# Expert stage in 512-column blocks, with one ring of weight units and every down tile split in three

### Which function is being tuned?

```python
gates, idx = lax.top_k(aff, cap)
xg = jax.vmap(lambda hb, ib: hb[ib])(h, idx)
a = jnp.einsum("becd,edf->becf", xg, w_gate)
u = jnp.einsum("becd,edf->becf", xg, w_up)
y = jnp.einsum("becf,efd->becd", jax.nn.silu(a) * u, w_down)
y = y * gates[..., None].astype(y.dtype)
return jax.vmap(lambda ib, yb: jnp.zeros((N, D), yb.dtype).at[ib.reshape(-1)].add(yb.reshape(-1, D)))(idx, y)
```

### What was edited?

The blocks are 512 columns wide: five of them and a last one of 192, whose hidden columns form two tiles of 96 rows for the down projection. Gate, up and down pieces are all "units" of up to 4096 elements per partition (2 MB), in one order: gate(n), up(n), down(n-1). There are six raw buffers and three for the high parts; the low part is written over the raw unit. A raw buffer is loaded again once TensorE has finished the unit that was in it (six units earlier), and a high buffer is rewritten once TensorE has finished the unit three earlier. All down tiles are now done as three fp32r matmuls. The high part of the tokens moves from VectorE to ScalarE, and ScalarE's silu of a block comes later in its order. In the core of the diff below, `counts` only corrects the semaphore's count for the unit that the first block has not.

```diff
-    FB = 384
-    NB = FF // FB
-    FL = FF - (NB - 1) * FB
-    wraw = at("wraw", [P, 4, DK, FL], 40)
-    we_hi = at("we_hi", [P, 2, DK, FL], 96, fp32r)
-    we_lo = at("we_lo", [P, 2, DK, FL], 124, fp32r)
-    wdn = at("wdn", [P, 2, 4, DM], 152)
+    FB = 512
+    NB = (FF + FB - 1) // FB
+    UN = 4096
+    RW, RH = 6, 3
+    wring = [at(f"wring{i}", [P, UN], 40 + 16 * i) for i in range(RW)]
+    lring = [at(f"lring{i}", [P, UN], 40 + 16 * i, fp32r) for i in range(RW)]
+    hring = [at(f"hring{i}", [P, UN], 136 + 16 * i, fp32r) for i in range(RH)]
+    xe_hi = at("xe_hi", [P, 2, DK, P], 20, fp32r)
+    xe_lo = at("xe_lo", [P, 2, DK, P], 28, fp32r)
     xg = at("xg", [P, DM], 184)
     xf = at("xf", [P, DK, P], 188)
-    xe_hi = at("xe_hi", [P, 2, DK, P], 192, fp32r)
-    xe_lo = at("xe_lo", [P, 2, DK, P], 200, fp32r)
-    sil = at("sil", [P, FL], 208)
-    hid = at("hid", [P, 2, FL], 209.75)
-    NS = 2
-    hidT = at("hidT", [P, 2, 4 - NS, P], 213.25)
-    hidT_hi = at("hidT_hi", [P, 2, NS, P], 215.25, fp32r)
-    hidT_lo = at("hidT_lo", [P, 2, NS, P], 221.25, fp32r)
-    wd_hi = at("wd_hi", [P, NS, DM], 20, fp32r)
-    wd_lo = at("wd_lo", [P, NS, DM], 28, fp32r)
-    yb = at("yb", [P, DM], 217.25)
+    sil = at("sil", [P, FB], 192)
+    hid = at("hid", [P, 2, FB], 194)
+    hidT_hi = at("hidT_hi", [P, 2, 4, P], 198, fp32r)
+    hidT_lo = at("hidT_lo", [P, 2, 4, P], 202, fp32r)
+    yb = at("yb", [P, DM], 206)
+    width = lambda b: FF - b * FB if b == NB - 1 else FB
+    tile_rows = lambda b: width(b) // 2 if b == NB - 1 else P
+    tiles = lambda b: width(b) // tile_rows(b)
+    halves = lambda n: 1
+    UNIT = [(kind, m, h) for n in range(PAIR) for kind, m in (("gate", n), ("up", n), ("down", n - 1))
+            for h in range(halves(m))]
+    UNITS = len(UNIT)
...
+        def load_gate_up(i, n, kind, h, u):
+            ee, b = BLOCKS[n]
+            w, kn = width(b), DK // halves(n)
+            need(sp, "w_ps", i * UNITS + (u - RW + 1))
+            sp.dma_start(wring[u % RW][:, 0:kn * w].rearrange("p (k c) -> p k c", c=w),
+                         t["w_" + kind][0, bass.ds(i * 2 + ee, 1), h * kn * P:(h + 1) * kn * P, b * FB:b * FB + w
+                                        ].squeeze(0).rearrange("(k p) c -> p k c", p=P)).then_inc(w_in[u % RW], 16)
...
-                    need(sp, "lo_ok", i * UNITS + (u - 3))
...
+        def gate_up(i, n, kind, h):
+            ee, b = BLOCKS[n]
+            w, kn, u = width(b), DK // halves(n), unit_at(kind, n, h)
+            if kind == "gate" and h == 0:
                 need(pe, "hid_ok", i * PAIR + (n - 1))
                 if b == 0:
                     pe.wait_ge(S["xe_ok"], i * 2 + (ee + 1))
-            for k in range(DK):
-                last = split3(pe, bank[2 * (n % 2) + m][:, 0:w], xe_hi[:, ee, k, :], xe_lo[:, ee, k, :],
-                              we_hi[:, m, k, 0:w], we_lo[:, m, k, 0:w], k == 0, k == DK - 1)
-            last.then_inc(S["gu_ps"], 1)
+            pe.wait_ge(S["lo_ok"], i * UNITS + (u + 1))
+            for k in range(kn):
+                kk = h * kn + k
+                last = split3(pe, bank[2 * (n % 2) + (kind == "up")][:, 0:w], xe_hi[:, ee, kk, :], xe_lo[:, ee, kk, :],
+                              hring[u % RH][:, k * w:(k + 1) * w], lring[u % RW][:, k * w:(k + 1) * w],
+                              kk == 0, kk == DK - 1)
+            last.then_inc(S["w_ps"], counts(i, u))
...
+        def down(i, n, b, h, u):
+            if h == 0:
+                pe.wait_ge(S["hlo_ok"], i * PAIR + (n + 1))
+                if b == 0:
+                    need(pe, "ye_ok", i * 2 + (1 if n >= NB else 0))
+            pe.wait_ge(S["lo_ok"], i * UNITS + (u + 1))
+            r, tn = tile_rows(b), tiles(b) // halves(n)
+            for jj in range(tn):
+                j = h * tn + jj
                 for half in (0, 1):
-                    first, final = b == 0 and j == 0, b == NB - 1 and j == len(chunks(b)) - 1
-                    cs = slice(half * 512, (half + 1) * 512)
-                    if j < NS:
-                        last = split3(pe, bank[6 + half][:, :], hidT_hi[:, n % 2, j, :], hidT_lo[:, n % 2, j, :],
-                                      wd_hi[:, j, cs], wd_lo[:, j, cs], first, final)
-                    else:
-                        last = pe.matmul(bank[6 + half][:, :], hidT[0:c, n % 2, j - NS, :], wdn[0:c, n % 2, j, cs],
-                                         start=first, stop=final)
-            last.then_inc(S["d_ps"], 1)
+                    cs = slice(jj * DM + half * 512, jj * DM + (half + 1) * 512)
+                    last = split3(pe, bank[6 + half][:, :], hidT_hi[0:r, n % 2, j, :], hidT_lo[0:r, n % 2, j, :],
+                                  hring[u % RH][0:r, cs], lring[u % RW][0:r, cs],
+                                  b == 0 and j == 0, b == NB - 1 and j == tiles(b) - 1)
+            last.then_inc(S["w_ps"], 1)
...
+        def high_unit(i, kind, n, u):
+            c, r = columns(kind, n), rows_of(kind, n)
+            landed(act, i, u)
+            need(act, "w_ps", i * UNITS + (u - RH + 1))
+            act.activation(hring[u % RH][0:r, 0:c], wring[u % RW][0:r, 0:c], ACT.Copy
+                           ).then_inc(S["hi_ok"], counts(i, u))
...
+                for kind in ("gate", "up"):
+                    for h in range(halves(n)):
+                        if before:
+                            high_unit(i, kind, n, unit_at(kind, n, h))
                 if before:
-                    high_unit(i, n, b, 0)
-                    gate_unit(i, n - 1, pb)
-                    high_unit(i, n, b, 1)
-                    high_down(i, n - 1)
+                    for h in range(halves(n - 1)):
+                        high_unit(i, "down", n - 1, unit_at("down", n - 1, h))
+                    hidden_out(i, n - 1, pb)
+                gate_unit(i, n, b)
                 if b in (3, 4):
                     token_out(i * 2 + (ee + 1), b - 3, bank[4 + (n - 2) % 2])
-                if before:
-                    hidden_out(i, n - 1, pb)
-        for m in (0, 1):
-            high_unit(0, 0, 0, m)
+                    if b == 4:
+                        token_high(i * 2 + (ee + 1), 1 - ee)
...
+        def low_unit(i, kind, n, u):
+            c, r = columns(kind, n), rows_of(kind, n)
             v.wait_ge(S["hi_ok"], i * UNITS + (u + 1))
-            v.tensor_tensor(we_lo[:, m, :, 0:w], wraw[:, u % 4, :, 0:w], we_hi[:, m, :, 0:w].bitcast(fp32),
-                            ALU.subtract).then_inc(S["lo_ok"], 1)
+            v.tensor_tensor(lring[u % RW][0:r, 0:c], wring[u % RW][0:r, 0:c], hring[u % RH][0:r, 0:c].bitcast(fp32),
+                            ALU.subtract).then_inc(S["lo_ok"], counts(i, u))
...
+                before = not (isinstance(i, int) and i == 0 and n == 0)
+                pb = BLOCKS[n - 1][1]
+                for kind in ("gate", "up"):
+                    for h in range(halves(n)):
+                        if before:
+                            low_unit(i, kind, n, unit_at(kind, n, h))
+                            if kind == "gate" and h == 0:
+                                hidden(i, n - 1, pb)
+                            if kind == "up" and h == 0 and b == 1 and not (isinstance(i, int) and i == 0 and ee == 0):
+                                result(i * 2 + (ee - 1), i, unit_at("down", n - 2, 0))
                 if b == 5:
-                    split_tokens(i * 2 + (ee + 1), 1 - ee)
-        for m in (0, 1):
-            low_unit(0, 0, 0, m)
-        split_tokens(0, 0)
+                    low_tokens(i * 2 + (ee + 1), 1 - ee)
+                if before:
+                    for h in range(halves(n - 1)):
+                        low_unit(i, "down", n - 1, unit_at("down", n - 1, h))
+                    low_hidden(i, n - 1, pb)
```

More of the change, by code:

```diff
@@ L475, in build @@
     xst = [sem(f"xst{i}") for i in range(2)]
-    wraw_in = [sem(f"wraw_in{i}") for i in range(4)]
-    wdn_in = [sem(f"wdn_in{i}") for i in range(2)]
+    w_in = wm_in + wh_in
+    w_base = [16 * MU // 3] * 3 + [16 * HC] * 3
     def over_out(eng, first, second):
@@ L500, in over_experts, with unit_at, last_of, columns @@
             body(i)
-    def down_in(eng, i, n):
-        if n < 0:
-            eng.wait_ge(wdn_in[1], i * (16 * DN_TOTAL[1]))
-        else:
-            eng.wait_ge(wdn_in[n % 2], i * (16 * DN_TOTAL[n % 2]) + 16 * DN_AT[n])
-    width = lambda b: FL if b == NB - 1 else FB
-    chunks = lambda b: [(j, min(P, width(b) - j * P)) for j in range((width(b) + P - 1) // P)]
+    width = lambda b: FF - b * FB if b == NB - 1 else FB
+    tile_rows = lambda b: width(b) // 2 if b == NB - 1 else P
+    tiles = lambda b: width(b) // tile_rows(b)
     BLOCKS = [(ee, b) for ee in (0, 1) for b in range(NB)]
     PAIR = len(BLOCKS)
[L513 to L519, removed]
+    halves = lambda n: 1
+    UNIT = [(kind, m, h) for n in range(PAIR) for kind, m in (("gate", n), ("up", n), ("down", n - 1))
```

(147 more changed lines are left out.)

35 lines of the change are left out of this document (5 added, 30 removed).

### Where does the old version spend its time?

One profiled execution on the slowest core, in us unless ns is written; L12 is line 12 of the kernel. 1 busy time (PEld: TensorE's weight loads), 2 busy tenths in 40 slices (PEclk: granted clock), 3 DMA queues, 4 the chain that ended last, 5 costly groups with the idle time before them and its releaser, 6 DMA issues.

```text
span 2600.0 us, 31570 instructions
## 1 busy us (share of the span) xinstructions
PE 2423.5 (93%) x11708; PEld 1940.1 (75%) x11708; DVE 1681.4 (65%) x1423; ACT 1340.8 (52%) x1503; POOL 374.4 (14%) x248
## 2 busy tenths in 40 slices
PE   7998899989998963999999999999999999999997
PEld 2547786456665853888888888888888888888886
DVE  5545545365554445777777776777777777777774
ACT  1313221136664332666666665665666666666663
POOL 0016400325553001010010010110110110110110
PEclk9999899989999976999999999999999999999998
DMA  7844311310001254999999999999999999999994
GB/s 262 298 146 134 98 49 52 116 35 1 0 1 49 100 193 143 331 354 358 369 357 348 368 359 336 374 354 346 375 352 347 374 352 345 377 352 345 376 353 158
DMA packets 355881, 652.49 MB, mean 251 GB/s; under 512 B 11462, under 2 KB 294474, under 8 KB 355117
## 3 DMA queue, kind: packets, MB, share of 16 engines
q1 hardware_dynamic: 347652, 622.96, 67.6%
q0 software_dynamic: 7616, 27.27, 3.7%
q10 hardware_dynamic: 488, 0.42, 0.1%
HBM read 621.26 MB, written 20.97 MB: 247 GB/s over the span
## 4 chain that ended last, share of the span: by engine, by line
issue 69%; PE 16%; POOL 9%; POOLq 2%; DMA 1%; DVE 1%; ACT 1%; DVEq 0%; ACTq 0%; SPq 0%
POOL prob L734 4%; PE psum L211 4%; PE psum L285 3%; PE psum L287 3%; PE psum L286 3%; PE psum L224 3%; POOL xg L748 2%; POOL out L766 1%; POOL rtmp L708 1%; POOLq L710 1%; PE psum L810 1%; DMA wmod<-in_w_mod 0%; POOLq L701 0%; PE psum L957 0%; PE psum L1035 0%
## 5 line engine op out<-in xcount | busy, mean ns | idle before, releaser
L1817 DVE TENSOR_TENSOR we_lo<-wraw,we_hi 128x3072 fp32r<-128x3072 f32 (+1 forms) x224 | 768.9, 3433 | 220.9 <-ACT we_hi L1364 220.9
L1364 ACT ACTIVATE we_hi<-wraw 128x3072 fp32r<-128x3072 f32 (+1 forms) x224 | 635.7, 2838 | 77.2 <-PE psum L287 73.3
L285 PE MATMUL psum<-we_hi,xe_hi 128*128 128x384 f32 (+1 forms) x1792 | 647.6, 361 | 17.0 <-issue 6.9
L287 PE MATMUL psum<-we_hi,xe_lo 128*128 128x384 f32 (+1 forms) x1792 | 610.7, 341 | 0.0
L286 PE MATMUL psum<-we_lo,xe_hi 128*128 128x384 f32 (+1 forms) x1792 | 609.6, 340 | 0.0
L285 PEld LDWEIGHTS psum<-we_hi,xe_hi 128*128 128x128 f32 x1792 | 338.5, 189 | 51.2 <-issue 45.1
L286 PEld LDWEIGHTS psum<-we_lo,xe_hi 128*128 128x128 f32 x1792 | 338.6, 189 | 17.5 <-issue 13.6
L287 PEld LDWEIGHTS psum<-we_hi,xe_lo 128*128 128x128 f32 x1792 | 337.9, 189 | 4.2
L1374 ACT ACTIVATE wd_hi<-wdn 128x2048 fp32r<-128x2048 f32 x112 | 215.0, 1920 | 222.4 <-PE psum L1099 222.4
L1830 DVE TENSOR_TENSOR wd_lo<-wdn,wd_hi 128x2048 fp32r<-128x2048 f32 x112 | 256.7, 2292 | 60.6 <-ACT wd_hi L1374 60.6
L1099 PE MATMUL psum<-wdn,hidT 128*128 128x512 f32 (+1 forms) x512 | 240.8, 594 | 0.0
(11 more groups left out here) (289 smaller groups left out, 3338.5 us busy)
## 6 DMA issues: line engine op xcount, KB each, us to landing
wdn<-in_w_down SPq DMA_DIRECT2D x112, 1536.0 KB, 8.2
wraw<-in_w_gate SPq DMA_DIRECT2D x96, 1536.0 KB, 12.1
wraw<-in_w_up SPq DMA_DIRECT2D x96, 1536.0 KB, 14.9
wraw<-in_w_gate SPq DMA_DIRECT2D x16, 1792.0 KB, 12.5
wraw<-in_w_up SPq DMA_DIRECT2D x16, 1792.0 KB, 16.4
wmod<-in_w_mod SPq DMA_DIRECT2D x24, 1024.0 KB, 7.7
wh<-in_w_in SPq DMA_DIRECT2D x12, 512.0 KB, 4.5
xstat<-in_x POOLq DMA_DIRECT2D x8, 512.0 KB, 6.1
```

The costliest lines, as they stand in the source:

```text
L285: pe.matmul(ps, hi, w_hi, start=first, stop=False)
L287: return pe.matmul(ps, lo, w_hi, start=False, stop=last)
L1364: act.activation(we_hi[:, m, :, 0:w], wraw[:, u % 4, :, 0:w], ACT.Copy).then_inc(S["hi_ok"], 1)
L1817: v.tensor_tensor(we_lo[:, m, :, 0:w], wraw[:, u % 4, :, 0:w], we_hi[:, m, :, 0:w].bitcast(fp32), ALU.subtract).then_inc(S["lo_ok"], 1)
```

### How fast was the old version?

| what | value |
|---|---|
| time, median of 3 | 2599.14 us (2595.18 to 2612.55) |
| the profiled execution's own time (its span) | 2600.0 us |
| TensorE busy (PE) | 2423.5 us, 93% |
| VectorE busy (DVE) | 1681.4 us, 65% |
| ScalarE busy (ACT) | 1340.8 us, 52% |
| HBM read | 621.26 MB |
| TensorE busy in 1200 to 1400 us | 200.00 of 200.00 us |
| DMA share and rate in 1200 to 1400 us | 1.02, 359 GB/s |
| mean granted clock | 0.968 |

### What did the forecast say?

TensorE was taken to set the pace from 1040 us, with DMA close behind; 64 us of saved work against 80 to 85 us of new stalls gave about 20 us slower, 2620 us, range 2555 to 2700.

### What happened to the run time?

Slower: a run takes 1.4% more time than it did.

The kernel with the change took 2638.05 us (median; 2636.39 to 2641.62) against 2598.47 us for the kernel before: a ratio of 1.0142, 95% interval 1.0106 to 1.0178. It is slower by about 1.4%, 40 us.

What follows compares the result with a forecast made beforehand.

Steps and rivals of the forecast that it cites:

- the work saved: TensorE per expert: gate and up 59.7 to 59.5 us, down 34.4 to 30.4; 4 us less, 64 in all.
- the new wait: TensorE before down(n-1) of the 192-column block: stall near 4 us an expert, 1 to 1.5 more after; 80 to 85 us.
- The stretch of 98.10 us: TensorE before the change: busy for all 98.10 us of one expert at the full clock, so it sets the pace.
- the 192-column matmul: Split matmul in gate and up, 48 an expert: about 0.09 us each, estimated from the slope between 384 and 512 columns.
- The other fear: Tail above: 192-column split matmuls at the plain rate, 48 costing about 17 us instead of 4.5; time near 2720 us.
- DMA waits: Loads of full blocks: 2 MB per 5.6 us, some 370 GB/s against today's 361, so some DMA waits likely.

### Why was the prediction right, and where its steps missed?

The prediction was 2620 us, slower by about 20 us, range 2555 to 2700; measured were 2638.05 us against 2598.47, 40 us slower. The side and the range held, and so did the two opposed steps behind them, the work saved and the new wait. The size was half of what came, and one large term, the clock, was missing.

**The main cause of the measured outcome** is the wait that the prediction named. Ahead of the down unit that follows the gate and up units of the 192-column block, ScalarE and VectorE need about 8.8 us in a row (3.63 + 4.42 + 0.68 and the hand-overs) from the moment a high buffer comes free, and TensorE has only 5.6 us of other work. It stands idle for 3.3 us in every expert, and its granted clock falls from 1.00 to 0.50, which costs 1.6 to 3.1 us more. With a fourth high buffer (for which the output tile moved onto the token tile's place) the kernel took 2579.7 us, 58 us less, and an expert inside the loop's body 95.3 us instead of 100.3. With three buffers and no short block (widths 512, 512, 512, 384, 384, 448) it took 2601.8 us and 95.4 us. In both the wait at that place was gone. That the two give nearly the same 5 us is in part chance: the mixed blocks have a new wait of 2.2 us in every expert and some 0.7 us less work.

**The work that was saved: mechanism right, size too large.** The prediction took gate and up from 59.7 to 59.5 us an expert and down from 34.4 to 30.4, 4.2 us less. (The stretch of 98.10 us that it calls one expert is 1.4 us longer than an expert, 96.7 us; no term was worked out from it.) Measured: an expert took 96.7 us before; after, 100.3 less 3.3 + 2.7 + 0.9 us of waits and slow clock leaves 93.4, so 3.3 us less, 53 us in 16 experts instead of 64. The mis-sized term is the 192-column matmul. It was put at 0.09 us from the slope between 384 and 512 columns; in the trace such matmuls start 0.11 us apart, and 48 of them make 1.0 us an expert. A weight load takes as long there (13 of them 1.41 us in 1502 to 1505 us), and so may be what sets the distance; that was not tested. The other fear, that they run at the rate of plain fp32 (near 17 us for 48), did not come true: 48 x 0.11 is 5.3 us. Its price was also too low: 12.5 us in 16 experts are 200 us on top of 2620, or some 120 if the waits of 80 us vanish behind the slow matmuls, so near 2740 us at the least and not 2720.

**The waits: right in place, somewhat too large.** Forecast were near 4 us at the short block and 1 to 1.5 us behind it, put at 80 to 85 us in all (16 x 5 to 5.5 is 80 to 88). Measured: 3.3 us, and 0.9 us ahead of the second gate unit of the next expert (listed as at most 0.8 us of waiting for a low part), 67 us in all.

**What was missing: the clock.** The forecast priced the wait at its length only. Behind one wait 13 matmuls took 5.68 us instead of 3.0, behind the next 12 took 4.43 us instead of 2.7; over the 16 experts that is some 37 us, seven of them with 2.7 to 3.1 us and nine with 1.6 to 1.9. That standing idle is the cause was shown by filling the wait with 14 useless matmuls of 512 columns: the wait for the chain stayed, the clock stayed at 1.00, and the expert inside the body took 97.7 us instead of 100.3. (That kernel as a whole took 2649.6 us, because the same filler made the loop's end dearer.) By the Trainium skill, TensorE: Matmul & The Clock Gate, section The HAM clock gate, the clock is either 1.2 or 2.4 GHz, according to how busy TensorE has been; the trace agrees, with 0.43 and 0.23 us between matmuls of 512 columns.

**DMA waits: forecast as likely, none came.** ScalarE's waits after name only TensorE, and DMA moved 349 GB/s in 1200 to 1400 us where it had moved 359: the waits on TensorE also slow the loads.

**The loop's end: not in the prediction.** Each of the six times that the loop goes back to its start, TensorE stopped for 1.7 to 1.8 us before and 1.1 to 1.4 us after, and behind one of the six stops before the clock fell too. With the end of the stage, where TensorE waited 4.3 us before and lost 1.6 us more to the clock, and 0.9 us after, this gives the kernel after some 9 us back.

The sum nearly closes: 67 us of waits and 37 us of slow clock, less 53 us of work and the 9 us, are 42 us more; from the first to the last matmul of the experts 40.6 us more were measured (1612.3 and 1571.7). The stage also began 3.6 us earlier in the profiled execution, which leaves the 37.1 us by which the spans differ (2637.1 and 2600.0). So it was partly luck that the forecast came as near as 20 us: the missing 37 us and the 11 us of work that was not saved were half made up for by waits that were priced too high and by the loop's and the stage's end.

With the wait gone by a fourth buffer the kernel was 21 us faster than before, not the 53 us of saved work: two waits of 0.7 us for low parts stayed in an expert, and the expert that crosses the loop's end took mostly 3.4 us more than the other, where before it had taken 1.9.

### What carries over to other kernels?

When blocks are widened and the rest of the width falls into one short block, work out for every unit how much work the consuming engine has between the release of a buffer and that unit's need, and set it against the whole chain that refills the buffer; the short block is where that fails, whatever the mean says. A wait on TensorE is to be priced with the slow matmuls behind it: here 3.3 us of waiting cost 1.6 to 3.1 us more. A saving inside a loop body is to be checked in the iterations that cross the loop's end as well: with a fourth buffer an expert inside the body took 1.4 us less than before, and one that crosses the loop's end none.

### What did the runs show of the hardware that was not expected?

- At the loop's end TensorE stood idle for reasons that no semaphore shows, and for how long depended on the kernel: 1.7 to 1.8 us before, 1.1 to 1.4 us after, 2.4 to 2.5 us with four high buffers, 2.5 us and then 1.8 to 3.6 us more with the filler in both experts, 3.5 to 4.2 us with the mixed blocks (5.3 once). Going back to the loop's start belongs to it: the first pair of experts stands ahead of the loop, and in none of these five kernels is there such a stop at the step from it to the second pair, where nothing goes back. In the kernel after, the DMA engines had run dry at that moment; with four buffers they were fully busy:

```profile
1614.50:1615.00 0.50, 0.00 (x0) 1.00 0.05 20
```

```profile
1607.50:1608.00 0.50, 0.00 (x0) 1.00 1.03 385
```

(stretch, length, PE busy, clock, DMA share, GB/s). The first is of the kernel after, the second of the one with four buffers. The Trainium skill, Runtime: NRT & Kernel Launch, section Instruction fetch mechanics, says that a taken branch to a place outside the fetched window makes the engine fetch instructions by DMA before it goes on. That fits the place, but the fetch itself was only argued: no run moved or shortened the loop, and why added instructions make the stop so much longer stays open.
- The length of an idle time alone did not decide whether the clock fell. It fell behind shorter ones than 3.3 us: behind the 2.43 us at the loop's end with four buffers it went to 0.50 within a microsecond, behind the 2.2 us waits of the mixed blocks in 5 of 16 experts, and in the kernel before behind one of six stops of 1.7 to 1.8 us. And it stayed at 1.00 behind two longer stops of the mixed blocks, 3.48 and 3.56 us. The first of these two (stretch, length, PE busy, clock, DMA share, GB/s):

```profile
1801.00:1804.00 3.00, 0.00 (x0) 1.00 1.05 386
1804.00:1807.00 3.00, 2.75 (x12) 1.00 1.05 388
```

- With 112 instead of 128 partitions in the down loads, the DMA engines showed the same share (1.05 and 1.04) at 225 instead of 385 GB/s, and the kernel took 2977 us (2932 to 3016). That the partition count is the reason was not isolated.
